# Indexer of a hybrid decoder block: 144 keys in place of 272 for the first tile of queries

**Trace summary.** One profiled execution on the slowest core, in us unless ns is written; L12 is line 12 of the kernel. 1 busy time (PEld: TensorE's weight loads), 2 busy tenths in 40 slices (PEclk: granted clock), 3 DMA queues, 4 the chain that ended last, 5 costly groups with the idle time before them and its releaser, 6 DMA issues.

```text
span 1646.6 us, 29540 instructions
## 1 busy us (share of the span) xinstructions
PE 1612.4 (98%) x12187; PEld 1543.2 (94%) x12187; DVE 966.2 (59%) x1116; ACT 720.4 (44%) x742; POOL 85.6 (5%) x149
## 2 busy tenths in 40 slices
PE   6999999999999999999999999999999999999998
PEld 5999999999999998999999999999888999999886
DVE  4565688773345556676556666665445666666453
ACT  6343355443443334565445445554333334434332
POOL 0000050000000001111231000000000000000000
PEclk9999999999999999999999999999999999999999
DMA  6644455555556454467565556564455565655551
GB/s 210 183 154 153 154 176 162 169 171 162 173 175 196 154 179 128 128 214 235 180 203 168 187 171 200 163 197 183 175 204 183 175 197 163 200 179 203 204 193 63
DMA packets 249092, 290.97 MB, mean 177 GB/s; under 512 B 9681, under 2 KB 235314, under 8 KB 248626
## 3 DMA queue, kind: packets, MB, share of 16 engines
q1 hardware_dynamic: 242242, 279.31, 52.2%
q0 software_dynamic: 2176, 6.46, 1.2%
q10 hardware_dynamic: 4608, 4.23, 0.8%
HBM read 283.66 MB, written 6.32 MB: 176 GB/s over the span
## 4 chain that ended last, share of the span: by engine, by line
PE 92%; DVE 5%; ACT 1%; issue 0%; DMA 0%; SPq 0%; ACTq 0%; POOL 0%; DVEq 0%; POOLq 0%
PE ps L596 24%; PE ps L597 24%; PE ps L598 24%; PE ps L941 5%; PE ps L944 5%; PE ps L943 5%; DVE w_lo L1277 2%; ACT w_hi L985 1%; PE ps L699 1%; PE ps L675 1%; PE ps L639 1%; DVE score L1366 0%; DVE xs L1421 0%; DVE top L1365 0%; DVE xs L1424 0%
## 5 line engine op out<-in xcount | busy, mean ns | idle before, releaser
L596 PE MATMUL ps<-u_hi,w_hi 128*128 128x258 f32 (+2 forms) x2976 | 854.0, 287 | 5.4 <-DVE z_v L1391 3.8
L597 PE MATMUL ps<-u_lo,w_hi 128*128 128x258 f32 (+2 forms) x2976 | 845.7, 284 | 0.0
L598 PE MATMUL ps<-u_hi,w_lo 128*128 128x258 f32 (+2 forms) x2976 | 844.8, 284 | 0.0
L1277 DVE TENSOR_TENSOR w_lo<-raw,w_hi 128x2048 fp32r<-128x2048 f32 x262 | 603.0, 2302 | 379.1 <-ACT w_hi L985 379.0
L985 ACT ACTIVATE w_hi<-raw 128x2048 fp32r<-128x2048 f32 x262 | 501.5, 1915 | 579.5 <-PE ps L598 407.7
L596 PEld LDWEIGHTS ps<-u_hi,w_hi 128*128 128x128 f32 x2976 | 564.1, 190 | 11.2 <-DVE z_v L1391 4.2
L597 PEld LDWEIGHTS ps<-u_lo,w_hi 128*128 128x128 f32 x2976 | 564.2, 190 | 0.3
L598 PEld LDWEIGHTS ps<-u_hi,w_lo 128*128 128x128 f32 x2976 | 564.1, 190 | 0.0
L941 PE MATMUL ps<-w_hi,hid_hi 128*128 128x512 f32 x352 | 137.8, 391 | 0.0
L944 PE MATMUL ps<-w_lo,hid_hi 128*128 128x512 f32 x352 | 137.1, 390 | 0.0
L943 PE MATMUL ps<-w_hi,hid_lo 128*128 128x512 f32 x352 | 137.1, 389 | 0.0
(11 more groups left out here) (263 smaller groups left out, 1263.5 us busy)
## 6 DMA issues: line engine op xcount, KB each, us to landing
raw<-in_w_in_dram SPq DMA_DIRECT2D x48, 2048.0 KB, 8.5
raw<-in_w_ffn_gate_dram SPq DMA_DIRECT2D x22, 2048.0 KB, 8.0
raw<-in_w_ffn_up_dram SPq DMA_DIRECT2D x22, 2048.0 KB, 8.1
raw<-in_w_ffn_down_dram SPq DMA_DIRECT2D x20, 2048.0 KB, 7.8
raw<-in_w_out_dram SPq DMA_DIRECT2D x8, 2048.0 KB, 9.3
raw<-in_w_branch_hgrn_dram SPq DMA_DIRECT2D x8, 1024.0 KB, 5.8
raw<-in_w_branch_dsa_dram SPq DMA_DIRECT2D x8, 1024.0 KB, 8.8
gate_spill<-gate_st ACTq DMA_DIRECT2D x32, 129.0 KB, 4.0
```

The source lines that it names most:

```text
L596: mm(acc, w_hi[s][:, k, :], mov_hi(k), start=(k == first), stop=False)
L597: mm(acc, w_hi[s][:, k, :], mov_lo(k), start=False, stop=False)
L598: ins = mm(acc, w_lo[s][:, k, :], mov_hi(k), start=False, stop=(k == last))
L1277: v.tensor_tensor(w_lo[m % 4][:], raw[(m // 2) % 2][:, :, P * (m % 2):P * (m % 2) + P], w_hi[m % 4][:].bitcast(F32), ALU.subtract).then_in ...
```

**Starting point.**

- time, median of 3 runs: 1646.04 us (1646.01 to 1647.71)
- the profiled execution's own time: 1648.21 us
- its span: 1646.6 us
- TensorE busy (PE): 1612.4 us, 98%
- VectorE busy (DVE): 966.2 us, 59%
- ScalarE busy (ACT): 720.4 us, 44%
- GpSimd busy (POOL): 85.6 us, 5%
- mean granted clock of TensorE: 0.998

**Task.**

```python
def dsa_mix(q, k, v, qi, ki, wi, topk):      # topk = 64
    wi = wi * (IDX_HEADS ** -0.5)
    ...
    def block(inp):
        bi, qb, qib, wib = inp
        qpos = bi * Q_BLOCK + jnp.arange(Q_BLOCK)
        causal = key_pos[None, :] <= qpos[:, None]
        s_idx = jnp.einsum('bqhd,bsd->bqhs', qib, ki) * (IDX_HDIM ** -0.5)
        score = jnp.einsum('bqh,bqhs->bqs', wib, jax.nn.relu(s_idx)).astype(f32)
        score = jnp.where(causal[None], score, -jnp.inf)
        _, sel = lax.top_k(score, topk)
        valid = sel <= qpos[None, :, None]
        ...
```

**Patch.** For tile `t`, the scoring matmuls, the rectifying, the adding, the mask, the search and the bias work on the first `END + P * t` keys: 144 for tile 0 (`END` is 16 + 128), 272 for tile 1 as before. The number of instructions stays the same.

```diff
--- before.py
+++ after.py
@@ -480,13 +480,15 @@
                         .then_inc(iq_staged, 1)
             pool.wait_ge(score_added, IDXH + 2)
             for t in range(2):
-                pool.affine_select(out=score[t][:], in_=score[t][:], compare_op=ALU.is_ge, fill=FUTURE,
-                                   base=META + P * t, pattern=[[-1, T]], channel_multiplier=1)\
+                w = END + P * t
+                pool.affine_select(out=score[t][:, 0:w], in_=score[t][:, 0:w], compare_op=ALU.is_ge, fill=FUTURE,
+                                   base=META + P * t, pattern=[[-1, w]], channel_multiplier=1)\
                     .then_inc(score_masked, 1)
             for t in range(2):
                 pool.wait_ge(chosen, t + 1)
-                pool.affine_select(out=bias[:, t, :], in_=bias[:, t, :], compare_op=ALU.is_ge, fill=-BIG,
-                                   base=META + P * t, pattern=[[-1, T]], channel_multiplier=1)\
+                w = END + P * t
+                pool.affine_select(out=bias[:, t, 0:w], in_=bias[:, t, 0:w], compare_op=ALU.is_ge, fill=-BIG,
+                                   base=META + P * t, pattern=[[-1, w]], channel_multiplier=1)\
                     .then_inc(bias_ready, 1)
 
 
@@ -672,7 +674,8 @@
                         for t in range(2):
                             for b in range(2):
                                 half = slice(64 * b, 64 * b + 64)
-                                ins = mm(ps[2 + 2 * b + t][:, 0:T], iq_st[u // 2][half, P * t:P * t + P], ki[half, :],
+                                ins = mm(ps[2 + 2 * b + t][:, 0:END + P * t], iq_st[u // 2][half, P * t:P * t + P],
+                                         ki[half, 0:END + P * t],
                                          start=True, stop=True)
                                 if t == 1:
                                     ins.then_inc(scored, 1)
@@ -1058,7 +1061,8 @@
                 act.wait_ge(scored, 4 * i + (u + 1))
                 act.wait_ge(score_added, 4 * i + (u + 1))
                 for t in range(2):
-                    activation(relu[u % 2][t][:], ps[2 + 2 * (u % 2) + t][:, 0:T], ACT.Relu).then_inc(relu_done, 1)
+                    w = END + P * t
+                    activation(relu[u % 2][t][:, 0:w], ps[2 + 2 * (u % 2) + t][:, 0:w], ACT.Relu).then_inc(relu_done, 1)
                 split()
 
             loop(U_QFI, 4, 4, score_unit)
@@ -1347,8 +1351,9 @@
                     dve.wait_ge(relu_done, 8 * i + (2 * u + 2 + 4))
                     dve.wait_ge(score_added, 4 * i + (u + 2))
                     for t in range(2):
-                        ins = v.scalar_tensor_tensor(score[t][:], relu[u % 2][t][:],
-                                                     iw_tok[:, t, ds(4 * i + u, 1)], score[t][:], ALU.mult, ALU.add)
+                        w = END + P * t
+                        ins = v.scalar_tensor_tensor(score[t][:, 0:w], relu[u % 2][t][:, 0:w],
+                                                     iw_tok[:, t, ds(4 * i + u, 1)], score[t][:, 0:w], ALU.mult, ALU.add)
                     ins.then_inc(score_added, 1)
                     ahead(4 * i + m, m)
                     dve.wait_ge(projected, 4 * i + (m + 1))
@@ -1361,9 +1366,10 @@
                 add_score(i, 0)
 
             def top_keys(t, rounds):
+                row = score[t][:, 0:END + P * t]
                 for r in range(rounds):
-                    link(v.max(top8[:], score[t][:]))
-                    link(v.match_replace(score[t][:], top8[:], score[t][:], TAKEN))
+                    link(v.max(top8[:], row))
+                    link(v.match_replace(row, top8[:], row, TAKEN))
 
             for u in range(8):
                 m = U_QFI + 16 + u
@@ -1373,8 +1379,9 @@
                     top_keys(u // 2, 4)
                     if u % 2:
                         t = u // 2
-                        link(v.tensor_scalar(bias[:, t, :], score[t][:], TAKEN, BIG, ALU.is_equal, ALU.mult))
-                        v.tensor_scalar(bias[:, t, :], bias[:, t, :], -BIG, None, ALU.add).then_inc(chosen, 1)
+                        w = END + P * t
+                        link(v.tensor_scalar(bias[:, t, 0:w], score[t][:, 0:w], TAKEN, BIG, ALU.is_equal, ALU.mult))
+                        v.tensor_scalar(bias[:, t, 0:w], bias[:, t, 0:w], -BIG, None, ALU.add).then_inc(chosen, 1)
                 if u == 4:
 
                     dve.wait_ge(sig_ready, 2)
```

**Forecast.** The prediction took TensorE to set the pace in scoring and VectorE's search to be the chain from 198.18 us on. It summed 1646.04 - 1.2 - 1.8 - 0.6 = 1642.4 us, range 1640.6 to 1644.6 us.

**Outcome.** Change in run time: -0.31%.

Over 13 runs of each kernel the changed one takes 1641.29 us (1638.97 to 1644.81), the kernel before 1646.19 us (1643.10 to 1648.35). The ratio is 0.9969, 95% interval 0.9961 to 0.9978: 5.1 us faster, at least 3.6 and at most 6.4.

What follows compares the result with a forecast made beforehand.

Steps and rivals of the forecast that it cites:

- The scoring blocks lose 1.2 us: Scoring stage on TensorE: four of a block's eight records move 144 columns in place of 272, taken to save 1.2 us.
- the bound from the gram stage: Scoring stage: gram records of 128 columns take 0.128 us against 0.14 here, so weight loading may leave only 0.4 us.
- The search loses 2.2 us, of which 1.8 stay: VectorE's search of tile 0: eight rounds with mask and bias save 2.2 us; waiting for projections gives back about 0.4.
- It counts because TensorE starves later: TensorE after 226 us: it idles 3.18 us of 12, enough to absorb the search's gain.
- The low clock may go: 0.6 us at even odds: TensorE behind that idle: clock 0.91 over 14 us costs about 1.3 us; a shorter idle may save it, counted 0.6.
- What stands elsewhere only moves earlier: Rest of the kernel: claimed only to move earlier, with no term of its own in the sum.
- The feared case: Narrower records drain no faster; earlier buffer release makes a weight load collide, longer clock drop: about 1649.5 us; slower 0.03.

**Why the prediction was right in direction and in order of size.**

The main cause of the measured 5.1 us (ratio 0.9969, 0.9961 to 0.9978) is two stretches in series that each got shorter, the scoring on TensorE and the search on VectorE, and behind the second a lower TensorE clock that went away. Counted in traces with one stage narrowed at a time, from the first scoring block to the first gram block (the start of the next stage), they are 1.72 + 1.84 + 1.50 = 5.06 us; with both narrowed it is 5.08 us. The forecast was 1642.4 us, from 1646.04, with terms of 1.2, 1.8 and 0.6 us; 1641.29 was measured. Which terms missed:

- *The scoring blocks lose 1.2 us.* Right in place, too small. A block fell from 1.12 to 0.91 us, and with the narrow scoring alone TensorE's restart behind the search came 1.72 us earlier. The step that failed was the bound from the gram stage, where a 128-column record takes 0.128 us: set beside the 0.14 us of a scoring record, it put weight loading down for up to 1.7 of the possible 2.1 us. But scoring records run two at a time. Each uses 64 of the array's 128 rows, and the two heads of a block sit on opposite halves; in the traces of both kernels the two records of a pair start 0.006 to 0.012 us apart. From the second pair of a block to the third are 0.229 us where the second has 272 columns, and 0.123 us where it has 144, so the columns set the price. Two pairs of a block now have 144 columns, which saves 2 x 0.107 = 0.21 us a block, 1.7 us over eight. A gram record uses all 128 rows, and the next starts 0.11 us behind it, for 128 columns: nearly the same price per column, so the nearness of 0.128 and 0.14 us was no sign of weight loading. The Trainium skill (TensorE: Matmul & The Clock Gate, Part 3: Packing small matmuls) says that matmuls placed on different tiles of the array run concurrently; the trace agrees, by the starts of the pairs.
- *The search loses 2.2 us, of which 1.8 stay.* Right. A max fell from 444 to 299 ns and a replace from 426 to 291 ns, 0.28 us for a round and 2.24 us for eight; the two bias operations fell from 302 to 234 ns. With the search alone narrowed the restart came 1.84 us earlier, since VectorE now catches up with TensorE in the first units and waits for it (0.3 us in the trace).
- *It counts because TensorE starves later.* Right. The idle stretch fell from 3.18 to 1.32 us, so VectorE's saving was fully used.
- *The low clock may go: 0.6 us at even odds.* Half right, too small. It went in both traces of the changed kernel, and was worth 1.5 us where 1.3 us had been read. Filling the idle stretch of the kernel before with spare matmuls, with the restart where it was, brought the same 1.55 us; with the scoring alone narrowed the idle was 3.18 us, and the clock 0.91 behind it.
- *What stands elsewhere only moves earlier.* Wrong. Both traces of the changed kernel lose 1.4 to 1.5 us behind a later wait of 2.3 us, where the clock now falls to a mean of 0.86 over 12 us; in the trace before it stayed at 1.00 behind the same wait. With that wait filled by matmuls the clock stayed at 1.00 and the 1.5 us came back. Narrowing the scoring alone brought the late drop too, narrowing the search alone did not. So the two profiled spans differ by 3.7 us and not by 5.1.

That these spans differ by 3.7 us, close to the 3.6 us of the three terms, is luck: 0.5 us too little for the scoring and 0.9 us too little for the clock are offset by the 1.4 us of the late drop, which was put at nothing.

The median moved by 4.9 us all the same. The mean clock of a run gives an estimate why: the traces with neither the early drop of the clock, behind the search's idle stretch, nor the late one, behind the later wait, have 0.999, those with one 0.998, the one with both 0.997. Of 27 later runs of the kernel before, the ten at 1645.91 to 1646.30 us, the median among them, have 0.997, as with both drops. The changed kernel's median run, at 1641.29 us, has 0.998, as with one. By that the medians differ by the 3.6 us of the two stages and by one drop. Not every run has the drops: six of the 13 runs of the changed kernel have 0.999 and take 1638.97 to 1639.91 us, and five of the 27 of the kernel before have 0.999, at 1643.06 to 1644.02 us. None of these runs was traced, so which drop falls how often stays an estimate. Why the same wait of 2.3 us is followed by the low clock in three traces and not in three others stays open.

The feared case, that earlier buffer releases lengthen the starved stretch, did not come: the narrower records did take less time, and that stretch got shorter.

**What to carry to other kernels.**

When a helper engine's chain starves TensorE, look at the idle's length and at the clock behind it; here cutting an idle stretch from 3.2 to 1.3 us was worth 1.9 us directly and 1.5 us in clock, and the matmul spacing right behind the restart (0.227 against 0.126 us) shows which of the two one is looking at. Spare matmuls in the idle stretch recovered the clock's part by themselves here, 1.55 us. Before the price of one matmul record is held against another's, see whether they run one at a time: here a scoring record of 0.14 us ran beside another. And when single runs scatter by more than the effect, compare intervals inside traces from a common event: here they agreed to 0.05 us, while the times of one kernel lay 5 to 6 us apart.

**What the runs showed of the hardware that was not expected.**

- A wait of 2.34 us was followed by a stretch of low clock in some traces and not in others, with the same instructions around it. In the changed kernel the matmuls behind it run 0.21 us apart until 622.6 us, and 0.12 us apart from then on.
- The start of the kernel has more than one length. In the traces where the first scoring block starts near 93 us, TensorE ran 58 or 59 matmuls from 30 to 40 us, in those near 90 us 80 or 81, though it is busy all the time in both. The spacing of the matmuls tells why, though the clock column reads 1.00 in both: 258 columns every 0.215 us, which is 1.2 GHz, and every 0.12 us behind that. The change comes at 35.6 to 35.8 us in the traces with the long start, and at 27 to 28.5 us in the others. Why it comes when it does stays open. The kernel before and the one with the search alone narrowed, which are the same up to there, and two matmuls of the kernel before:

```profile
30.00:40.00 10.00, 10.00 (x58) 9.03 (x59) 3.18 (x5) 4.95 (x6) 0.00 (x0) 1.00 0.50 163
```

```profile
30.00:40.00 10.00, 10.00 (x80) 9.41 (x79) 5.73 (x10) 7.54 (x9) 0.00 (x0) 1.00 0.48 154
```

```profile
35.14 0.42 PE L598 MATMUL ps<-u_hi,w_lo 128*128 128x258 f32 x1
35.35 0.42 PE L596 MATMUL ps<-u_hi,w_hi 128*128 128x258 f32 x1
```

- A search operation keeps more than the keys' share of its time: from 272 to 144 keys (53%) max and replace keep 67 to 68% of their time.
